# A chain's next input and its p block go into dead blocks of its arena

**Profiler page.** How to read it: one execution, slowest core, us unless ns; L and a number is a source line. 1 busy time by engine, 2 the same in 40 slices (tenths; PEclk the granted TensorE clock), 3 DMA queues, 4 the chain that set the end, 5 groups by cost and what they waited for, 6 DMA issues and landing times.

```text
span 3247.1 us, 46641 instructions; the slowest of 8 cores (3213.3 to 3247.1 us)
## 1 busy us (share of the span) xinstructions
PE 3081.9 (95%) x15776; PEld 1446.8 (45%) x15776; DVE 1475.4 (45%) x2583; ACT 1658.3 (51%) x2936; POOL 881.8 (27%) x551
## 2 busy tenths in 40 slices
PE   5989986899999999999999999999999999999998
PEld 2444443444444444444444444444444444444443
DVE  3460163625354555446443354556424455445614
ACT  3476044654556455544555545555564645655452
POOL 0240051314133242424213142232312224142402
PEclk9999998999999999999999999999999999999999
DMA  8749959578986465563635544463644644344441
GB/s 201 166 109 180 173 166 216 171 169 199 258 208 210 152 195 184 161 228 143 221 126 192 205 143 166 143 185 111 207 177 148 199 152 178 130 147 158 143 172 65
DMA packets 84760, 556.65 MB, mean 171 GB/s; under 512 B 9680, under 2 KB 9936, under 8 KB 27600
## 3 DMA queue, kind: packets, MB, share of 16 engines
q1 hardware_dynamic: 74304, 485.31, 42.7%
q0 software_dynamic: 10224, 68.36, 14.8%
HBM read 564.83 MB, written 85.46 MB: 200 GB/s over the span
## 4 chain that ended last, share of the span: by engine, by line
PE 82%; DMA 7%; DVE 6%; issue 3%; ACT 2%; SPq 0%; DVEq 0%; ACTq 0%; POOLq 0%
PE ps L725 31%; PE ps L1134 24%; PE ps L732 13%; PE ps L1167 6%; DMA mring<-ws 3%; PE ps L1067 2%; DMA xT<-xs 1%; PE ps L1176 1%; PE ps L763 1%; PE ps L1047 1%; DVE ar L751 1%; DVE h L787 1%; DMA h<-x 1%; DMA sring<-wsb 1%; PE ps L1027 1%
## 5 line engine op out<-in xcount | busy, mean ns | idle before, releaser
L725 PE MATMUL ps<-xT,mring 128*128 128x512 bf16 x4096 | 916.3, 381 | 14.2 <-DVE xT L773 5.7
L1134 PE MATMUL ps<-mring,ar 128*128 128x512 bf16 x4096 | 922.2, 379 | 5.2 <-DMA mring<-ws 3.1
L725 PEld LDWEIGHTS ps<-xT,mring 128*128 128x128 bf16 x4096 | 393.7, 98 | 491.3 <-issue 45.2
L1134 PEld LDWEIGHTS ps<-mring,ar 128*128 128x128 bf16 x4096 | 392.6, 98 | 466.9 <-issue 21.5
L781 POOL TENSOR_TENSOR h<-h,lnr_sb 128x1024 f32<-128x1024 f32 x128 | 306.9, 2401 | 853.2 <-ACT rstd L745 432.4
L732 PE MATMUL ps<-sring,xT 128*128 128x512 bf16 x2048 | 469.0, 386 | 6.7 <-DMA sring<-wsb 5.8
L1119 ACT ACTIVATE tmpa<-ps 128x512 f32<-128x512 f32 x512 | 304.7, 596 | 268.6 <-PE ps L725 266.5
L787 DVE SCALAR_TENSOR_TENSOR h<-h,ps 128x512 f32<-128x512 f32 x256 | 173.8, 681 | 566.5 <-PE ps L1134 512.5
L732 PEld LDWEIGHTS ps<-sring,xT 128*128 128x128 bf16 x2048 | 202.0, 100 | 255.7 <-issue 31.1
L782 POOL TENSOR_TENSOR h<-h,lnr_sb 128x1024 f32<-128x1024 f32 x128 | 305.0, 2389 | 12.7 <-POOL h L781 0.4
L1120 ACT ACTIVATE ar<-tmpa 128x512 bf16<-128x512 f32 x456 | 287.2, 630 | 40.8 <-ACT tmpa L1119 1.5
(11 more groups left out here) (139 smaller groups left out, 2750.5 us busy)
## 6 DMA issues: line engine op xcount, KB each, us to landing
mring<-wsb SPq DMA_DIRECT2D x224, 1024.0 KB, 5.7
sring<-wsb SPq DMA_DIRECT2D x116, 1024.0 KB, 6.1
lnr_sb<-lnr SPq DMA_DIRECT2D x32, 1024.0 KB, 5.9
wsb<-ws POOLq DMA_DIRECT2D x23, 1024.0 KB, 17.5
h<-x SPq DMA_DIRECT2D x32, 512.0 KB, 9.1
mring<-ws POOLq DMA_DIRECT2D x16, 1024.0 KB, 20.8
wsb<-mring SPq DMA_DIRECT2D x16, 1024.0 KB, 20.2
y<-h SPq DMA_DIRECT2D x32, 512.0 KB, 6.3
```

Of the source, the lines that this page charges most:

```text
L725: ins = h.matmul(ps[b.i][:], lhsT=wt[:, (m * 8 + kc) * 128:(m * 8 + kc + 1) * 128], rhs=xT[c][:, kc, :], start=(kc == 0), stop=(kc == 7))
L1134: ins = h.matmul(ps[b.i][:], lhsT=hid(kk)[:, t * 128:(t + 1) * 128], rhs=wt[:, kc * 512:(kc + 1) * 512], start=(kk == 0), stop=(kk == 31))
```

**Starting point.**

| what | before |
|---|---|
| median time | 3253.4 us |
| profiled execution | 3248.94 us; span of its slowest core (5) 3247.1 us |
| spans of the 8 cores | 3213.3 to 3247.1 us |
| TensorE (PE) busy | 3081.9 us, 95% of the span |
| ScalarE, VectorE, GpSimd busy | 1658.3, 1475.4, 881.8 us |
| mean granted TensorE clock of core 5 | 0.984 of full speed |
| loads of `pT` from `pt` | 16 of 256 KB, 10.9 us median to landing (4.1 to 30.4) |
| loads of `xT` from `xt`, `xs`, `xtb` | 2, 4 and 4 of 1024 KB; 16.4, 14.6 and 8.7 us median |

**Computes.**

```python
h = x
for i in range(2):                       # layer 0: gated linear attention, layer 1: window attention
    mix = gla_mixer(h, ...) if i % 2 == 0 else swa_mixer(h, ...)
    h = layer_norm(ALPHA * h + mix, ln1_g[i], ln1_b[i])
    h = layer_norm(ALPHA * h + sqrelu_mlp(h, w_up[i], w_down[i]), ln2_g[i], ln2_b[i])
    gate = sigmoid(h @ ple_w_gate[i] + ple_b_gate[i])
    h = h + gate * (p[i] @ ple_w_proj[i])
```

**Modification.**

`x_of` gives the input of a job: for the ten jobs whose input is loaded it is blocks 24 to 31 of the chain's arena, and for the others `xT` as before. The load is issued when the former job of the chain starts its `post`, no longer after it (and after the spill). The p block gets blocks 16 and 17 and is loaded at the start of its own `post`; before, a loader filled one tile `pT` shared by both chains as soon as the `post` before had read it. The low-rank block `gkl` moves from block 30 to 16. The blocks of `pre0` that hold scaled keys and scores (24 to 29) now share their place with the input.

```diff
-        A_Q, A_K, A_V, A_G, A_KH, A_KHT, A_A, A_GKL, A_OG = 0, 4, 8, 16, 24, 26, 28, 30, 30
+        A_Q, A_K, A_V, A_G, A_KH, A_KHT, A_A, A_GKL, A_OG = 0, 4, 8, 16, 24, 26, 28, 16, 30
+        A_X, A_P = 24, 16
...
-                yield O("pool", lambda h, layer=layer, g=g: h.dma_start(out=pT[:].rearrange("p k t -> p (k t)"), in_=pt_d[layer, g]), [], ["pT"], 5e5, dma_key="pT", also=late)
...
+        def loaded(j):
+            return j >= 2 and (j < 4 or jobs[j][0] != jobs[j - 2][0])
+
+        def x_of(c, j):
+            if loaded(j):
+                ar, blk, an = arena(c)
+                return blk(A_X, 8).rearrange("p (k t) -> p k t", k=8), lambda ts=range(NT): an(A_X, 8, ts)
+            return xT[c], lambda ts=range(NT): xn(c, ts)
+
         def load_x(c, g, layer=0):
+            ar, blk, an = arena(c)
             if layer == 1:
-                yield O("sp", lambda h: h.dma_start(out=xT[c][:].rearrange("p k t -> p (k t)"), in_=xs_d[g]), [f"xs{g}"], xn(c), 1.05e6, dma_key=f"yT{c}")
+                yield O("sp", lambda h: h.dma_start(out=blk(A_X, 8), in_=xs_d[g]), [f"xs{g}"], an(A_X, 8), 1.05e6, dma_key=f"yT{c}")
...
+        def load_p(c, g, layer):
+            ar, blk, an = arena(c)
+            yield O("pool", lambda h: h.dma_start(out=blk(A_P, 2), in_=pt_d[layer, g]), [], an(A_P, 2), 5e5, dma_key=f"p{c}")
...
                 yield from my_turn("post", j)
+                yield from load_p(c, g, layer)
+                if j + 2 < NJ and loaded(j + 2):
+                    yield from load_x(c, *job_of(j + 2))
                 yield from post(c, j, g, layer)
                 if layer == 0 and g in spilled:
                     yield from spill(c, g)
                 ended.add(j)
-                if j + 2 < NJ and job_of(j + 2) != (g, 1):
-                    yield from load_x(c, *job_of(j + 2))
-                    if job_of(j + 2)[1]:
-                        yield from load_h(c, *job_of(j + 2))
+                if j + 2 < NJ and loaded(j + 2) and job_of(j + 2)[1]:
+                    yield from load_h(c, *job_of(j + 2))
                 state["turn"] += 1
```

More of the change, by code:

```diff
@@ L487, in build_nc @@
         S_b = sb("S_b", [128, 4, 256], BF16)
-        pT = sb("pT", [128, 2, G], BF16)
+        spare = sb("spare", [128, G], F32)
         wpj = sb("wpj_sb", [128, 2048], BF16)
@@ L686, in load_x @@
             elif g < straight:
-                yield O("pool", lambda h: h.dma_start(out=xT[c][:].rearrange("p k t -> p (k t)"), in_=xt_d[g]), [], xn(c), CAST, dma_key=f"xT{c}")
+                yield O("pool", lambda h: h.dma_start(out=blk(A_X, 8), in_=xt_d[g]), [], an(A_X, 8), CAST, dma_key=f"xT{c}")
             else:
-                yield O("sp", lambda h: h.dma_start(out=xT[c][:].rearrange("p k t -> p (k t)"), in_=xtb_d[g]), [f"xtb{g}"], xn(c), 1.05e6, dma_key=f"yT{c}")
+                yield O("sp", lambda h: h.dma_start(out=blk(A_X, 8), in_=xtb_d[g]), [f"xtb{g}"], an(A_X, 8), 1.05e6, dma_key=f"yT{c}")
         first_unit = {}
@@ L720, in mmul, with fm_op, tm_op @@
             return O("pe", f, reads, [b], n, fill=[b], after=after)
-        def fm_op(b, wt, wres, m, c):
+        def fm_op(b, wt, wres, m, xs):
+            X, xr = xs
             def f(h):
                 for kc in range(8):
-                    ins = h.matmul(ps[b.i][:], lhsT=wt[:, (m * 8 + kc) * 128:(m * 8 + kc + 1) * 128], rhs=xT[c][:, kc, :], start=(kc == 0), stop=(kc == 7))
+                    ins = h.matmul(ps[b.i][:], lhsT=wt[:, (m * 8 + kc) * 128:(m * 8 + kc + 1) * 128], rhs=X[:, kc, :], start=(kc == 0), stop=(kc == 7))
                 return ins
-            return mmul(b, [wres] + xn(c), 1.73, f)
-        def tm_op(b, wt, wres, t, c):
+            return mmul(b, [wres] + xr(), 1.73, f)
+        def tm_op(b, wt, wres, t, xs):
+            X, xr = xs
             def f(h):
                 for kc in range(8):
-                    ins = h.matmul(ps[b.i][:], lhsT=xT[c][:, kc, t * 128:(t + 1) * 128], rhs=wt[:, kc * 512:(kc + 1) * 512], start=(kc == 0), stop=(kc == 7))
+                    ins = h.matmul(ps[b.i][:], lhsT=X[:, kc, t * 128:(t + 1) * 128], rhs=wt[:, kc * 512:(kc + 1) * 512], start=(kc == 0), stop=(kc == 7))
                 return ins
-            return mmul(b, [wres] + xn(c, [t]), 1.73, f)
+            return mmul(b, [wres] + xr([t]), 1.73, f)
         def copy_op(out, in_, reads, writes, n=1.0, drop=()):
@@ L793, in wo_tile @@
                 b = Bank()
-                yield tm_op(b, wt, wres, t, c)
+                yield tm_op(b, wt, wres, t, (xT[c], lambda ts: xn(c, ts)))
                 if t == NT - 1:
@@ L806, in pre0 @@
             ar, blk, an = arena(c)
+            xs = x_of(c, j)
             qtT = [blk(hd) for hd in range(4)]
@@ L813, in pre0 @@
             if j == 1:
-                fb = [wpj[:, 0:1024].bitcast(F32), wpj[:, 1024:2048].bitcast(F32), pT[:].rearrange("p k t -> p (k t)").bitcast(F32), bgb[:].bitcast(F32)]
-                fn = ["wpjA", "wpjB", "pT", "bgb"]
+                fb = [wpj[:, 0:1024].bitcast(F32), wpj[:, 1024:2048].bitcast(F32), spare[:], bgb[:].bitcast(F32)]
+                fn = ["wpjA", "wpjB", "spare", "bgb"]
             else:
@@ L821, in pre0 @@
             U = L0_UNITS
-            xr = xn(c)
             b = Bank()
@@ L826, in f @@
                     pp = slice(kc % 4 * 32, kc % 4 * 32 + 32)
-                    ins = h.matmul(ps[b.i][pp, :], lhsT=wgl[:, kc, :], rhs=xT[c][:, kc, :], start=(kc < 4), stop=(kc >= 4))
+                    ins = h.matmul(ps[b.i][pp, :], lhsT=wgl[:, kc, :], rhs=xs[0][:, kc, :], start=(kc < 4), stop=(kc >= 4))
                 return ins
-            yield mmul(b, ["wgl"] + xr, 1.73, f)
+            yield mmul(b, ["wgl"] + xs[1](), 1.73, f)
             yield O("dve", lambda h, b=b: h.tensor_copy(out=gkl, in_=ps[b.i][:]), [b], an(A_GKL), 0.68, drop=[b])
@@ L847, in vproj @@
                     b = Bank()
-                    yield tm_op(b, wt, wres, t, c)
+                    yield tm_op(b, wt, wres, t, xs)
                     yield copy_op(blk(A_V + 2 * t + half), lambda b=b: ps[b.i][:], [b], an(A_V + 2 * t + half), drop=[b])
@@ L855, in qk @@
                 b = Bank()
-                yield fm_op(b, wq[1], wq[2], hd, c)
+                yield fm_op(b, wq[1], wq[2], hd, xs)
                 yield O("dve", lambda h, b=b: h.scalar_tensor_tensor(out=qtT[hd], in0=ps[b.i][:], scalar=QSCALE, in1=E, op0=ALU.mult, op1=ALU.mult), [b, en], an(A_Q + hd), 0.68, drop=[b])
                 b = Bank()
-                yield fm_op(b, wk[1], wk[2], hd, c)
+                yield fm_op(b, wk[1], wk[2], hd, xs)
                 yield O("dve", lambda h, b=b: h.tensor_tensor(out=ktT[hd], in0=ps[b.i][:], in1=X, op=ALU.mult), [b, xn], an(A_K + hd), 0.68, drop=[b])
@@ L885, in pre0 @@
                     b = Bank()
-                    o = tm_op(b, wt, wres, t, c)
+                    o = tm_op(b, wt, wres, t, xs)
                     gates.append(o)
@@ L1012, in pre1 @@
                     b = Bank()
-                    yield fm_op(b, wt, wres, m, c)
+                    yield fm_op(b, wt, wres, m, xs)
                     yield O("dve", lambda h, b=b, cc=cc: h.tensor_scalar(out=blk(cc), in0=ps[b.i][:], scalar1=small[:, SM_BQ + cc:SM_BQ + cc + 1], scalar2=0.125, op0=ALU.add, op1=ALU.mult),
@@ L1026, in f @@
                     for kc in range(8):
-                        ins = h.matmul(ps[b.i][:, 0:256], lhsT=xT[c][:, kc, t * 128:(t + 1) * 128], rhs=wt[:, 2048 + kc * 256:2048 + (kc + 1) * 256], start=(kc == 0), stop=(kc == 7))
+                        ins = h.matmul(ps[b.i][:, 0:256], lhsT=xs[0][:, kc, t * 128:(t + 1) * 128], rhs=wt[:, 2048 + kc * 256:2048 + (kc + 1) * 256], start=(kc == 0), stop=(kc == 7))
                     return ins
-                yield mmul(b, [wres] + xn(c, [t]), 0.9, f)
+                yield mmul(b, [wres] + xs[1]([t]), 0.9, f)
                 yield O("dve", lambda h, b=b, t=t: h.tensor_tensor(out=v_sb[:, t + 1, :].rearrange("p (c a e) -> p c a e", c=2, a=3)[:, :, 0:3:2, :], in0=ps[b.i][:, 0:256].rearrange("p (c a e) -> p c a e", c=2, a=2), in1=small[:, SM_BV:SM_BV + 256].rearrange("p (c a e) -> p c a e", c=2, a=2), op=ALU.add), [b, "small"], [f"v{t + 1}"], 0.43, drop=[b])
@@ L1113, in mlp @@
                     b = Bank()
-                    o = fm_op(b, wt, wres, m, c)
+                    o = fm_op(b, wt, wres, m, (xT[c], lambda: xn(c)))
                     o.rank = MLP
@@ L1143, in mlp @@
                         yield from ln_stats(c, t)
+        def load_p(c, g, layer):
+            ar, blk, an = arena(c)
+            yield O("pool", lambda h: h.dma_start(out=blk(A_P, 2), in_=pt_d[layer, g]), [], an(A_P, 2), 5e5, dma_key=f"p{c}")
         def post(c, j, g, layer):
+            ar, blk, an = arena(c)
+            pT = blk(A_P, 2)
             li = lnctr[0]
@@ L1175, in f2 @@
                         for k2 in range(2):
```

(4 more changed lines are left out.)

**Effect.** The edit saved 0.86% of the run time.

The median time fell from 3252.06 us (4 runs) to 3222.26 us (4 runs), a ratio of 0.9914 with a 95% interval of 0.9901 to 0.9927. The profiled execution took 3219.62 us. The mean of its eight spans is 3209.5 us beside 3228.8 us before, and the slowest span is 3218.1 us beside 3247.1 us.

A forecast was written before the change was run, and what follows sets the result against it. The prediction took TensorE, busy for 95% of most of the span, as the bound, with filler missing between post 0 and pre 2. It summed 10 + 3 + 6 - 6 = 13 us gained, giving 3240 us, range 3220 to 3259 us.

The forecast's parts named there:

- one chain's feed-forward part fills the other chain's waits: Over most of the span, keeping TensorE busy for 95% of it; the filler is missing between post 0 and pre 2.
- The load of job 2's input leaves the chain and idle time is regained: Between post 0 and pre 2: load runs during the gates; 10 of 18.8 us idle and 3 us of clock loss regained.
- until they lack weights that wait for the gates' slots: Start of job 2: limit on how long its first projections can fill idle time; no size of its own given.
- The loads from xs: The four loads from xs cost TensorE 7.6 us in all; most goes, 6 us taken as gain.
- The first score block must wait for the last projection: Loaded jobs of layer 0: score block waits until the last gate projection read the input; 3 us each in jobs 2, 3.
- p's load is mostly hidden: Inside post: p's blocks are read some matmuls before the feed-forward part ends, so its 10.9 us should mostly be hidden.
- p could come too late: In 16 posts: p lands behind other GpSimd work, 2.5 us wait each, 40 us lost, 3280 us; slower given 0.18.
- The 13 us of the sum: Whole kernel: 10 + 3 + 6 - 6 = 13 us gained, 0.4%; faster given 0.58.

**Why the time fell, and why the forecast named the wrong place.**

The forecast was 3240 us, 13 us less than before, with a range of 3220 to 3259 us. The measured 3222.26 us lies in the range, near its lower edge, and that is luck: the gain has another cause and other places than the forecast's.

**The main cause is the PSUM banks.** The forecast took it that one chain's feed-forward part fills the other chain's waits everywhere but at the start of job 2. It did not at three other places, since the filler itself lacked banks. Before, p lay in its tile long ahead of the gates, so the scheduler put two to four groups of p matmuls in front of them as soon as TensorE had a gap. A p result can only be used when its gate is ready, some 50 us later in jobs 6, 10 and 14, and keeps its bank for that time. There three PSUM banks (where TensorE's results lie until another engine reads them) held p and four the transposes of the second norm, and one of eight was left for the other chain's feed-forward matmuls: a group of them, then a wait for ScalarE and VectorE to empty the bank. Each of the three places cost 6.3 to 7.3 us, 20.7 us together. With p loaded into blocks that are dead only after the feed-forward part, its matmuls cannot stand that far ahead. p's new place alone, without any early input, gave 0.9924 of the time before (0.9905 to 0.9944), with 28.1 us less in the mean of the cores, beside 0.9914 for the whole change; and with no data moved, an order that puts p behind its gate in those three jobs alone gave 0.9952 (0.9934 to 0.9969) and took away exactly those three steps. A further five steps of 1.2 to 1.4 us in other jobs came and went with the same order. The Trainium skill ("Perfetto Trace Analysis", section "Matmuls") says that independent matmul groups should rotate through different PSUM banks, so that the emptying of one overlaps the next group's matmuls. The trace agrees: with one bank to rotate through, the next group waited 2.30 us for it; with two, none waited.

**"The load of job 2's input leaves the chain and idle time is regained: 10 us, and 3 us of clock." Not so.** The first half is right: the first projection of job 2 began at 471.40 us instead of 509.01 (slowest cores; 465.0 instead of 504.6 in the mean of the cores). But its feed-forward part began at 634.4 us in the mean, before at 629.5. The projections now went in between the gates of job 1, whose last matmul ended at 523.2 us instead of 489.6 on the slowest cores. Those gates hold two of the three slots for small weights, so the weights of job 2 came later, and TensorE waited 10.57 us for them, up to 556.99. The forecast had named this bound ("until they lack weights that wait for the gates' slots") and given it no price; it took the whole term.

**"The loads from xs: most of 7.6 us." The wait went, the time did not.** No wait for an input is left in the trace after. Put late again, the xs loads cost 5.6 and 6.4 us at two places, so the 6 us taken for them were too few; but at the start of job 2 the early load cost 4.6 us on balance, by the traces, and the kernel with late inputs and p in the arena took 0.9896 of the time before (0.9866 to 0.9925), no more than the whole change with its 0.9914 (0.9883 to 0.9945) on the same chip.

**"The first score block must wait for the last projection: 6 us lost." Far too much.** Behind the last gate projection of job 2 TensorE waited 0.72 us for the first score block, and in job 3 not at all.

**"p's load is mostly hidden." Right, and the point was missed.** The forecast asked only whether p could come too late, and gave 40 us for that case. No matmul waits for p in the trace after. It never asked what p did by being early. This term was 0 in the sum. Measured, it is 20.7 us at the three places and some 6 us at the five small ones, in a median that fell by 29.8 us. The 13 us of the sum, which pointed the same way, were terms that together brought nothing that can be told.

**What stays open.** The order alone, forced in all jobs, took 3240.47 us; it lost some 8 us at 1150 to 1245 us, and why was not taken apart. The order for three jobs gained 15.8 us in the mean of the 20 expected. Its trace is 10.7 us behind the trace before at 1417 us, though up to there both kernels run in the same order; so this is the chip or the execution: the kernel before took 3239.0 us in the mean on this one and 3228.8 us on the other. Why the slowest core fell by 29.0 us between the two traces and the mean of the cores by 19.3 us is open too; the cores differ by what happens before 1417 us. Nor was it settled why early inputs with the old place of p made the kernel slower (3288.45 us beside 3253.68 to 3264.63 us); one 12.0 us wait for p on the slowest core is a part of it.

**What to carry to other kernels.**

An instruction that is ready early is not free: look at what it holds until its partner comes. When a scheduler fills gaps with short matmuls whose results must wait, count the PSUM banks parked that way at the places where another stage needs to rotate; binding such a matmul to the one that its consumer waits for is a one-line edit. And when a load leaves the critical chain, ask what its consumer will push aside: here the early projections held up the gates, and through them the slots for the next weights.

**What the runs showed of the hardware that was not expected.**

Here short waits cost more than their length. The stretch of the kernel before with the bank waits (busy time by engine, granted clock, DMA share, GB/s):

```profile
1530.00:1545.00 15.00, 10.68 (x64) 5.43 (x63) 7.02 (x15) 11.93 (x19) 14.11 (x6) 0.89 0.22 70
```

and the same work in the kernel after:

```profile
1528.00:1543.00 15.00, 15.00 (x95) 7.76 (x93) 9.34 (x19) 13.56 (x22) 13.91 (x6) 1.00 0.64 211
```

TensorE idled 4.3 us, and the granted clock fell to a mean of 0.89: the eight matmuls that follow the 2.30 us wait took 3.17 us, at the 1.2 GHz level for most of them, where eight others took 1.89 us at 2.4 GHz. The missing 0.11 of 15 us is 1.65 us on top of the idle time, 6 us together, which is about the step of 6.3 us.
